# Seven block products for eight in the output units of a feed-forward layer

## What was changed

The output units of a chunk are taken in pairs (256 output features by 1056 tokens, 512 hidden features deep). A pair is a 2 x 2 by 2 x 2 block product: output blocks of 128 features by 528 tokens, each block of hidden features two k-tiles. It is computed by seven block products in Winograd's form, with sums of weight blocks (GpSimd) and of hidden blocks (VectorE) ahead of them, and eight additions to `x` behind them: products 6, 3 and 7 accumulate onto what products 1, 5 and 6 left in their banks, products 1, 2, 4 and 5 open theirs with start=True. A product has 2 k-tiles x 3 passes x 2 cuts of 264 tokens = 12 matmuls. The rounding of the weights' high parts in the output units moves from GpSimd to ScalarE. The first products of a chunk are ordered so that three of them need only the first two input units. The last chunk leaves the loop, and in it ScalarE takes the finished tiles between the pairs. Eight semaphores take over a second use (renamed only).

```diff
+PAIRS = KT // 2
+PER_CHUNK = FT + PAIRS
+HALF = TOK // 2
+CUT_H = HALF // 2
+X11, X21, X22, T1, T2, T3, T4 = range(7)
+OPERAND = {1: X11, 2: X21, 3: X22, 4: T4, 5: T1, 6: T2, 7: T3}
...
+def pair_tables():
+    per = (1, 5, 2, 6, 3, 4, 7)
+    order = [(0, 1), (0, 5), (1, 1)] + [(0, k) for k in per[2:]] + [(1, k) for k in per[1:]]
+    order += [(p, k) for p in (2, 3) for k in per]
+    slot = {}
+    for n, s in enumerate((0, 1, 4, 2, 3, 5, 6, 7)):
+        slot[order[n]] = s
+    for n in range(8, 24):
+        slot[order[n]] = slot[order[n - 8]]
+    for n in range(24, 28):
+        slot[order[n]] = 8 + n - 24
+    highs = [(p, k) for p in range(PAIRS) for k in (1, 5, 6, 2, 3, 4)]
+    highs.remove((1, 1))
+    highs.insert(highs.index((0, 3)), (1, 1))
+    lows = [(p, k) for p in range(PAIRS) for k in (1, 5, 2, 6, 3, 4)]
+    lows.remove((1, 1))
+    lows.insert(lows.index((0, 6)), (1, 1))
+    sums = [(p, k) for p in range(PAIRS) for k in (5, 6, 3, 7)]
+    adds = [(p, k) for p in range(PAIRS) for k in (1, 5, 2, 6, 3, 4, 7)]
+    adds.remove((1, 1))
+    adds.insert(adds.index((0, 7)), (1, 1))
+    return order, slot, highs, lows, sums, adds
...
+H_PARTS = [(X11, 0), (T1, 0), (X11, 1), (T1, 1)] + [(t, i) for i in range(2) for t in (X21, T2, X22, T4, T3)]
+H_SUMS = [(T1, 0), (T1, 1)] + [(t, i) for i in range(2) for t in (T3, T2, T4)]
...
+        part_h = at("part_h", [P, 7, 2, HALF], F32R, M0)
+        part_l = at("part_l", [P, 7, 2, HALF], F32R, M0 + 7 * ROW)
+        part_raw = at("part_raw", [P, 7, 2, HALF], F32, M0 + 7 * ROW)
+        lo_raw = at("lo_raw", [P, 2, KT * P], F32, W0 + 4 * KT * P * 4)
+        spare_raw = [at("spare_raw0", [P, 4 * 2 * P], F32, M0 + 16 * ROW), at("spare_raw1", [P, 4 * 2 * P], F32, S0)]
+        hid = at("hid", [P, FT, 2, HALF], F32, M0 + 14 * ROW)
+        spare_h = at("spare_h", [P, 4 * 2 * P], F32R, M0 + 17 * ROW)
+        spare_l = [at("spare_l0", [P, 4 * 2 * P], F32R, M0 + 16 * ROW), at("spare_l1", [P, 4 * 2 * P], F32R, S0)]
...
+                for p in range(PAIRS):
+                    j = first + FT + p
+                    sp.wait_ge(w_split, c * PER_CHUNK + (j + 1))
+                    sp.dma_start(w_raw[:, j % 2, :].rearrange("p (k n) -> p k n", k=FT),
+                                 down[ds(c, 1), :, :, 2 * p * P:2 * (p + 1) * P].rearrange("c p k n -> (c p) k n"))\
+                        .then_inc(w_loaded[j % 2], 16)
...
+        def slot_of(l, last, p, k):
+            early = (FIRST[f"mlp{l}"] + 2) % 2
+            n = SLOT[(p, k)]
+            if n < 8:
+                buf, at_n = (early if n < 4 else 1 - early), n % 4
+                three = [w[:, buf, 2 * P * at_n:2 * P * (at_n + 1)] for w in (w_hi, w_lo, lo_raw)]
+            else:
+                three = [w[:, 2 * P * (n - 8):2 * P * (n - 7)] for w in (spare_h, spare_l[last], spare_raw[last])]
+            return [w.rearrange("p (k n) -> p k n", k=2) for w in three]
+
+        def block_of(l, p, m, half):
...
+        BANKS = [(4, 0, 6, 2) if FIRST[f"mlp{l}"] % 2 else (0, 4, 6, 2) for l in range(2)]
+
+        def product_bank(l, p, k):
+            return BANKS[l][(3 * p + {1: 0, 6: 0, 7: 0, 2: 1, 4: 1, 5: 2, 3: 2}[k]) % 4]
...
+                    for p in range(PAIRS):
+                        loaded(p)
+                        raw_sum(p, 5, raw_w(p, 1, 0), raw_w(p, 1, 1), ALU.add)
+                        sum_done(p, 5)
+                        raw_sum(p, 6, own_raw(p, 5), raw_w(p, 0, 0), ALU.subtract)
+                        if p != 1:
+                            low(p, 1, raw_w(p, 0, 0))
+                        low(p, 5, own_raw(p, 5))
+                        low(p, 2, raw_w(p, 0, 1))
+                        if p == 0:
+                            loaded(1)
+                            low(1, 1, raw_w(1, 0, 0))
+                        sum_done(p, 6)
+                        raw_sum(p, 3, raw_w(p, 0, 1), own_raw(p, 6), ALU.subtract)
+                        low(p, 6, own_raw(p, 6))
+                        low(p, 3, own_raw(p, 3))
+                        low(p, 4, raw_w(p, 1, 1))
+                        raw_sum(p, 7, raw_w(p, 0, 0), raw_w(p, 1, 0), ALU.subtract)
+                        low(p, 7, own_raw(p, 7))
...
+                    def bank_free(p, k):
+                        if (p, k) == (0, 1):
+                            pe.wait_ge(set_free, c * PER_CHUNK + (first + 2 + 3))
+                        elif (p, k) in ((0, 2), (1, 1)):
+                            pe.wait_ge(set_free, c * PER_CHUNK + (first + 3 + 3))
+                        elif k == 1:
+                            pe.wait_ge(S["wp_read"], added(l, c, p - 2, 3))
+                        elif k == 2:
+                            pe.wait_ge(set_free, c * PER_CHUNK + (first + FT + p - 1 + 3))
+                        elif k == 5 and p:
+                            pe.wait_ge(S["wp_read"], added(l, c, p - 1, 4))
+                        elif k == 6:
+                            pe.wait_ge(S["wp_read"], added(l, c, p, 1))
+                        elif k == 3:
+                            pe.wait_ge(S["wp_read"], added(l, c, p, 5))
+                        elif k == 4:
+                            pe.wait_ge(S["wp_read"], added(l, c, p, 2))
+                        elif k == 7:
+                            pe.wait_ge(S["wp_read"], added(l, c, p, 6))
+
+                    def product(p, k):
+                        weights_of(p, k)
+                        if p == 0:
+                            hidden_of(k)
+                        bank_free(p, k)
+                        hi, lo = slot_of(l, last, p, k)[:2]
+                        o, bank = OPERAND[k], product_bank(l, p, k)
+                        opens = k in (1, 2, 4, 5)
+                        for i in range(2):
+                            for n, (w, r) in enumerate(((hi, part_h), (hi, part_l), (lo, part_h))):
+                                for t in range(2):
+                                    mm = pe.matmul(ps[:, bank + t, 0:CUT_H], w[:, i, :], r[:, o, i, t * CUT_H:(t + 1) * CUT_H],
+                                                   start=opens and i == 0 and n == 0, stop=i == 1 and n == 2, skip_group_check=True)
+                        mm.then_inc(mm_out if k == 7 else S["wp_mm"], 1)
+
+                    product(0, 1)
+                    product(0, 5)
+                    product(1, 1)
+                    for k in (2, 6, 3, 4, 7):
+                        product(0, k)
+                    for k in (5, 2, 6, 3, 4, 7):
+                        product(1, k)
+                    for p in range(2, PAIRS):
+                        for k in (1, 5, 2, 6, 3, 4, 7):
+                            product(p, k)
...
-                base_h = l * FF_CHUNKS * FT
-
-                def chunk(c):
-                    for q in range(FT):
-                        n = c * FT + (base_h + q)
-                        act.wait_ge(S["hu_r"], n + 1)
-                        act.activation(hs[:, q % 2, :], hu[:, q % 2, :], ACT.Square).then_inc(S["hsq_r"], 1)
-                        act.wait_ge(S["hsq_r"], n + 1)
-                        act.activation(hh[:, q, :], hs[:, q % 2, :], ACT.Copy).then_inc(S["hh_r"], 1)
-
-                with act.Fori(0, FF_CHUNKS) as c:
-                    chunk(c)
...
+                    for q in range(2):
+                        square_hidden(q)
+                        high(X11, q, hid[:, q, 0, :])
+                        high_sum(T1, q)
+                    square_hidden(2)
+                    loaded(0)
+                    w_high(0, 1, block_of(l, 0, 0, 0))
+                    w_high_sum(0, 5)
+                    w_high_sum(0, 6)
+                    w_high(0, 2, block_of(l, 0, 0, 1))
+                    high(X21, 0, hid[:, 2, 0, :])
+                    high_sum(T2, 0)
+                    high(X22, 0, hid[:, 2, 1, :])
+                    high_sum(T4, 0)
+                    high_sum(T3, 0)
+                    loaded(1)
+                    w_high(1, 1, block_of(l, 1, 0, 0))
+                    square_hidden(3)
+                    high(X21, 1, hid[:, 3, 0, :])
+                    w_high_sum(0, 3)
+                    high_sum(T2, 1)
+                    high(X22, 1, hid[:, 3, 1, :])
+                    high_sum(T4, 1)
+                    high_sum(T3, 1)
+                    w_high(0, 4, block_of(l, 0, 1, 1))
+                    w_high_sum(0, 7)
+
+                    def pair_highs(p):
+                        loaded(p)
+                        if p != 1:
+                            w_high(p, 1, block_of(l, p, 0, 0))
+                        w_high_sum(p, 5)
+                        w_high_sum(p, 6)
+                        w_high(p, 2, block_of(l, p, 0, 1))
+                        w_high_sum(p, 3)
+                        w_high(p, 4, block_of(l, p, 1, 1))
+                        w_high_sum(p, 7)
...
+                    def add(p, k, cell, after=None):
+                        wait_product(dve, l, c, p, 7 if k == 8 else k)
```

(149 more changed lines are left out.)

177 lines of the change are left out of this document (105 added, 72 removed).

## The computation

```python
def mlp(x, w_up, w_down):
    h = jax.nn.relu(x @ w_up)
    return (h * h) @ w_down
# two layers: a recurrent mixer, then mlp; an attention mixer, then mlp
xp = xp + mlp(rmsnorm(xp, norm_mlp[layer]), w_up[layer], w_down[layer])
# d_model 1024, d_ff 4096, 1024 prompt tokens + 32 sample tokens, all float32
```

## The kernel as it stood

| | |
|---|---|
| median of 3 runs | 3114.7 us (3112.53 to 3116.29) |
| profiled execution | 3117.77 us, span 3116.0 us |
| busy TensorE / weight load | 93% / 87% of the span |
| busy VectorE / ScalarE / GpSimd | 42% / 25% / 35% |
| the chain that ended last | TensorE 86%, of which line 1696 (the matmul of all units) 67%; VectorE 7%; ScalarE 3% |

### Profiler output for the unedited kernel

How to read it: one execution, slowest core, us unless ns; L and a number is a source line. 1 busy time by engine, 2 the same in 40 slices (tenths; PEclk the granted TensorE clock), 3 DMA queues, 4 the chain that set the end, 5 groups by cost and what they waited for, 6 DMA issues and landing times.

```text
span 3116.0 us, 43274 instructions
## 1 busy us (share of the span) xinstructions
PE 2906.9 (93%) x17471; PEld 2704.4 (87%) x17471; DVE 1306.6 (42%) x1777; ACT 765.3 (25%) x1229; POOL 1081.2 (35%) x649
## 2 busy tenths in 40 slices
PE   7899899996899999999997996988799999999998
PEld 6889779976899999999995894654599999999998
DVE  4667266644422222222275786444234222222214
ACT  4443323311111110001124665434311100011103
POOL 2334223303343344433341231445432343433342
PEclk9999989977999999999998996899899999999999
DMA  4112110012111111111131113310210111111112
GB/s 159 41 28 62 31 28 1 1 31 89 37 45 39 42 44 50 47 41 39 44 114 45 28 55 96 112 29 1 76 43 28 45 51 47 47 37 40 47 47 76
DMA packets 237251, 153.10 MB, mean 49 GB/s; under 512 B 21260, under 2 KB 232901, under 8 KB 236186
## 3 DMA queue, kind: packets, MB, share of 16 engines
q1 hardware_dynamic: 223920, 120.12, 13.5%
q10 hardware_dynamic: 13212, 31.38, 2.8%
HBM read 133.46 MB, written 18.01 MB: 49 GB/s over the span
## 4 chain that ended last, share of the span: by engine, by line
PE 86%; DVE 7%; ACT 3%; issue 2%; POOL 1%; ACTq 1%; SPq 0%; DVEq 0%; DMA 0%; POOLq 0%
PE ps L1696 67%; PE ps L853 2%; PE ps L820 1%; PE ps L1864 1%; PE ps L1849 1%; PE ps L1868 1%; DVE hl L2834 1%; PE ps L1774 1%; POOL pr L670 1%; PE ps L906 1%; PE ps L1764 1%; PE ps L847 1%; DVE hu L2826 1%; PE ps L862 1%; ACT junk L1042 1%
## 5 line engine op out<-in xcount | busy, mean ns | idle before, releaser
L1558 POOL TENSOR_TENSOR w_hi<-w_raw,ones 128x512 fp32r<-128x512 f32 (+1 forms) x250 | 373.4, 1494 | 1557.3 <-PE ps L1696 1427.7
L1696 PE MATMUL ps<-xh,w_hi 128*128 128x352 f32 x2904 | 639.0, 328 | 67.3 <-DVE xl L2785 23.4
L1696 PE MATMUL ps<-xl,w_hi 128*128 128x352 f32 x2904 | 629.4, 325 | 0.0
L1696 PE MATMUL ps<-xh,w_lo 128*128 128x352 f32 x2904 | 629.4, 324 | 0.0
L1696 PEld LDWEIGHTS ps<-xh,w_hi 128*128 128x128 f32 x2904 | 499.8, 191 | 75.8 <-issue 57.1
L1696 PEld LDWEIGHTS ps<-xh,w_lo 128*128 128x128 f32 x2904 | 501.9, 189 | 0.0
L1696 PEld LDWEIGHTS ps<-xl,w_hi 128*128 128x128 f32 x2904 | 497.4, 189 | 0.0
L1561 POOL TENSOR_TENSOR w_lo<-w_raw,w_hi 128x512 fp32r<-128x512 f32 (+1 forms) x250 | 488.8, 1955 | 19.6
L2360 ACT ACTIVATE hs<-hu 128x1056 f32<-128x1056 f32 x64 | 69.6, 1088 | 1253.5 <-DVE hu L2826 1253.5
L2851 DVE TENSOR_TENSOR x<-x,ps 128x1056 f32<-128x1056 f32 x128 | 160.6, 1254 | 502.0 <-PE ps L1696 502.0
L1696 PE MATMUL ps<-hh,w_hi 128*128 128x352 f32 x1536 | 333.2, 325 | 13.7 <-DVE hl L2834 13.7
(11 more groups left out here) (403 smaller groups left out, 3012.6 us busy)
## 6 DMA issues: line engine op xcount, KB each, us to landing
w_raw<-in_w_up SPq DMA_DIRECT2D x64, 512.0 KB, 4.1
w_raw<-in_w_down SPq DMA_DIRECT2D x128, 256.0 KB, 2.7
w_raw<-in_w_in_rec SPq DMA_DIRECT2D x22, 512.0 KB, 3.9
x_spill<-x ACTq DMA_DIRECT2D x2, 4224.0 KB, 12.5
x<-x_spill ACTq DMA_DIRECT2D x4, 2112.0 KB, 7.5
w_raw<-in_w_in_att SPq DMA_DIRECT2D x16, 512.0 KB, 3.8
kpg<-in_cache_k SPq DMA_DIRECT2D x64, 128.0 KB, 2.0
vpg<-in_cache_v SPq DMA_DIRECT2D x64, 128.0 KB, 2.0
```

Source lines behind the costliest of these rows:

```text
L1558: pool.tensor_tensor(w_hi[:, j % 2, 0:n], w_raw[:, j % 2, 0:n], ones[:, 0:1].to_broadcast([P, n]), ALU.mult).then_inc(w_hi_done, 1)
L1696: mm = pe.matmul(ps[:, 3 * (j % 2) + t, 0:n], w[:, j % 2, k * P:(k + 1) * P], r[:, k, c0:c0 + n], start=(k == 0 and p == 0), stop=(k == kt ...
```

## Measured

Faster: a run takes 1.8% less time than it did.

The changed kernel took 3056.31 us (median of 4, 3056.24 to 3056.39), the kernel before 3113.61 us in the same comparison (median of 4, 3108.14 to 3116.29): a ratio of 0.9818, 95% interval 0.9801 to 0.9835, 57.3 us less.

The account below looks back on a forecast made before the run. TensorE was taken to set the pace of the feed-forward stages; 73 us gained, less 13 us at the passage, 6 us of waits and 5 us at the last pairs, left 49 us: 3066 us, range 3040 to 3096.

Parts of the forecast that it names:

- About 14 ns come with every matmul, however wide: Feed-forward matmuls on TensorE: 161 ns for 352 columns against 146.7 ns at 2.4 GHz, so 48 extra matmuls cost 0.7 us.
- the main term: Output units on TensorE: columns save 5.28 us a chunk, extra matmuls cost 0.7 us; 73 us gained in 16 chunks.
- the 4.6 predicted: Net gain in us per chunk in the output units, 5.28 us saved by columns less 0.7 us for 48 extra matmuls.
- More waiting in a steady chunk, 1.2 us predicted: Added TensorE waits per chunk: 0.8 us between input and output units, 0.4 us for banks and weights.
- the passage from input to output units: Start of a chunk's output units hangs on more eviction, square, sum and low-part steps: 0.8 us a chunk more, 13 us.
- waits for banks and weights: The 28 products of a chunk wait where the 8 units hardly stopped: 0.4 us a chunk, 6 us.
- the 0.9 that half of the old mean gave: Half a hidden low part on VectorE takes some 0.9 us, from 1.81 us for 1056 elements.
- Some 5 us over both layers: End of each layer: the last pair leaves two tiles to finish instead of one, costing some 5 us over both layers.
- GpSimd keeps up: GpSimd's four sums and seven low parts per pair, about 0.65 us each, take 7 us against 10.5 us of products.

## Looking back

### Why the direction was right and the size was nearly 10 us short

The forecast was 3066 us, 49 us less than before the change; the kernel took 3056.3.

**The main cause.** TensorE sets the pace of the feed-forward stages, and the output units give it an eighth fewer columns. Their 288 matmuls of 352 columns took 288 x 161 ns = 46.4 us of a chunk, the 336 of 264 columns take 336 x 121.2 ns = 40.7 us. With the waits, a steady chunk fell from 94.26 to 89.02 us. With each pair's first product computed twice, so that TensorE has eight products' work again, the kernel took 3129.7 us, 73.4 us more than the changed 3056.3 and 11.8 more than the kernel before in the same comparison: the product saved is the gain.

**"About 14 ns come with every matmul, however wide": wrong.** This is the step that failed in the main term. Two widths, 352 and 264, took 161 and 121.2 ns, in proportion to their columns to within 2 ns, so the 48 extra matmuls cost next to nothing and the net was 5.7 us a chunk for the 4.6 predicted, 17 us in 16 chunks. The step took the distance from 2.4 GHz of one width for a fixed cost, where one width can't tell fixed from proportional. The lower end is different again: with the same columns in cuts of 132, each matmul took 111.7 ns and the kernel 3617 us, and in the trace before the change matmuls of 2 columns came every 112 ns behind weights of 128 columns, matmuls with weights of 32 columns every 32 ns. The Trainium skill, page TensorE: Matmul & The Clock Gate, section LDWEIGHTS (loading the stationary operand), puts a load of 128 columns at 128 / 1.2 ns, by estimate about 107 ns. By that rule the floor is the weight load in front of every matmul, and the measured 111.7 ns agrees within 5%.

**More waiting in a steady chunk, 1.2 us predicted: right in kind, too large.** The forecast put 0.8 us a chunk on the passage from input to output units and 0.4 us on waits for banks and weights. The first was not there: in six steady chunks TensorE waited 4.7 us for low parts of the hidden blocks, 0.79 us a chunk, where it had waited 5.1 us, 0.85 a chunk, before. The second was: 1.8 us for weights in six chunks, 0.3 us a chunk. The matmuls gained 5.7 us and the chunk 5.24, so some 0.5 us were lost, half of them in these waits. A half low part took 0.70 us, not the 0.9 that half of the old mean gave: the old mean of 1.81 us had in it the slowing beside GpSimd (1.26 us with GpSimd idle beside it, up to 2.17 with GpSimd busy). 16 x 0.7 us is another 12 us in the change's favour.

**"Some 5 us over both layers" for the last pairs: far too small.** The last chunk of each layer, with what follows it, gave back 10.3 and 11.8 us of what a steady chunk gains. The term was the work on one more tile behind the last product of each layer. Behind the last products 4.7 and 8.5 us were lost, 13.2 for the 5 predicted; another 5.6 and 3.3 us were lost before their ends, for which the prediction had no term. In the last chunk VectorE has the finished tiles' low parts and squares between its 32 additions, and GpSimd beside it slows from 0.74 to 1.75 us per operation on a weight block. TensorE then waited up to 1.67 us at a time for weights. VectorE slows too: a tile's squares took 3.42 us beside GpSimd's splitting of the next stage's weights, 1.25 alone, and behind them TensorE waited 3.34 us for an addition. With VectorE's tile work left out of the last chunks (all but the first addition of squares), and nothing else changed, the kernel took 3041.2 us, and 12.5 of the 15.1 us were found in these two stretches, 7.7 of them behind the last products. So this work is shown as the cause of somewhat over half of the 22.1 us; the rest is not assigned. With the work kept, but ScalarE's weights moved ahead of its tiles and VectorE's tiles one pair later, the kernel took 3060.1 us: TensorE's waits for weights became waits of 3.34 and 3.42 us for banks.

**The end of the kernel.** Of the 11.8 us in layer 2, 8.5 lie behind the last product: TensorE waits 4.25 us for the last tiles' squares, and the sums and transposes behind it run at a granted clock of 0.50, 1.2 GHz, where before the change they ran at 1.00. With the wait filled with 34 matmuls the clock stayed up for some 2.5 us of the sums and then fell all the same, and the end was only 0.5 us shorter. So the slow clock stands for some 4 us (8.5 less the wait of 4.25), and what brings it down is not settled.

**GpSimd keeps up: right.** It was priced at 0.65 us for each operation on a block of 256 elements, 7 us a pair. In a steady chunk one took 0.74 us alone, 11 of them 8.1 us, within the 10.2 us of a pair's products, and TensorE waited 0.3 us a chunk for weights.

The errors went against each other: 17 and 12 us too little gain in the steady chunks, 17 us too little loss at the ends. 49 + 17 + 12 - 17 = 61 us is the difference of the two profiled spans, 61.5; the medians differ by 57.3. That the forecast came within 10 us of the time is owed in part to luck: had the ends lost no more than the 5 us forecast, it would have been nearly 30 us short.

### What to carry to other kernels

When TensorE sets the pace, as it did here at full clock, an algorithm with fewer block products pays by its columns, as long as every matmul stays wider than what its weight load needs; here 264 columns (121 ns) did and 132 (112 ns, for half the work) did not. Price a matmul from two widths of the trace, not from one. And ask for the last iteration separately: the helpers whose added work was free in a steady chunk (VectorE 56%, GpSimd 43% busy) had other work there, and over a quarter of the gain was lost in two chunks of sixteen.

### What the runs showed of the hardware

- float32r matmuls with a weight load each: 161 ns for 352 columns, 121.2 for 264, 111.7 for 132, at the granted clock 1.00. That is 0.458 ns a column at the wider two, and a floor near 112 ns; among the other float32 matmuls of the trace before, those of 2 columns came every 112 ns too, and those with weights of 32 columns every 32 ns. The Trainium skill, page TensorE: Matmul & The Clock Gate, section Back-to-back issue gap, has N / 2.4 + 2.5 ns for a single matmul, by estimate 149 and 112.5 ns for the wider two; the measured ones are 8% longer, and the measurement decides.
- A GpSimd tensor_tensor on a 128x256 block took 0.74 us beside VectorE's additions from PSUM and 1.75 us beside VectorE operations with two tensors from SBUF; those slowed too: adding a tile's squares took 1.25 us alone and up to 3.46 us beside GpSimd's splitting of 1024-element rows. The Trainium skill, page SBUF — State Buffer, section Who interferes with whom, says that a VectorE instruction with two SBUF inputs contends with a GpSimd instruction that reads SBUF, and one with at most one does not; the traces agree.
- The granted clock fell to 0.50 at the end of the changed kernel's trace and not at the same instructions of the trace before, and filling the idle stretch ahead of them with matmuls did not prevent it.
